# Each expert-row gather one unit later in GpSimd's order, and the neuron activations stored partition-major

## The chip, the cores and the metric

The kernel runs on one core of a Trainium2 chip. The metric is the device time of one execution in microseconds (us), lower is better. Before the change the median of three runs is 3444.47 us.

## What is computed

One layer of a hybrid backbone over 512 latent tokens of width 2048, with 256 context tokens. A token mixer (mLSTM heads and a convolution) comes first; the change does not touch it. Its second half is the PEER layer, and all of the change lies there:

```
def peer(h, w_query, sub_keys, u_emb, v_emb):
    q = (t @ w_query).reshape(T, PEER_HEADS, 2, PEER_HALF)
    s = jnp.einsum('thpk,pnk->thpn', q, sub_keys)
    s_val, s_idx = lax.top_k(s, PEER_TOPK)
    ...
    best, pos = lax.top_k(cand, PEER_TOPK)
    expert = ...            # 8 heads x 16 = 128 of 16384 experts for each token
    gate = jax.nn.softmax(best, -1)
    ub = jnp.take(u_emb, eb, axis=0)
    vb = jnp.take(v_emb, eb, axis=0)
    act = jax.nn.gelu(jnp.einsum('td,ted->te', tb, ub)) * gb
    return jnp.einsum('te,ted->td', act, vb)
```

Then comes a gated residual and a final RMSNorm. All data are float32.

## The kernel before, in words

Everything is written out by hand: five instruction streams (SyncE, GpSimd, ScalarE, VectorE, TensorE), each with its own order, and semaphores between them. Nothing is scheduled by a program.

PEER is computed in two ways at once. The first 384 tokens (TD) are computed densely: all 16384 experts, by matmuls. The last 128 tokens are computed sparsely: for slot n of 128, each of these tokens has its own expert, so one indirect DMA gathers 128 rows of 8 KB from `u_rows` (later from `v_rows`) into one of three buffers `rows_a`, `rows_b`, `rows_c` (n mod 3), and VectorE works on them.

The dense part has two stages of 128 units each.

- In the **neuron stage** unit u takes 1 MB of `u_emb` (128 experts), splits it into a high and a low part, and computes 384 activations for each of its 128 experts. SyncE loads the ring (four slots), ScalarE writes the high half (L1145), GpSimd the rest (`rest_half`, L807, two halves of 1024 columns for a unit), TensorE runs 48 matmuls (L2120). ScalarE applies Gelu (L1270) and stores the result to DRAM (`store_neurons`, L1249) with its own DMA queue. There are two split buffers, so the splits of unit u+2 are made while TensorE is in unit u and u+1.
- In the **sweep** each group of four stored units is loaded back (`weigh_load`, L648), multiplied by the gates of these experts (VectorE, L1971), split (L1326, L1975) and multiplied with `v_emb`.

The gates must first be turned into a table. From unit 44 (PRE) on, in six chunks of 12 units (units 44 to 115), TensorE runs *gate groups* between the neuron matmuls (L2498, four small matmuls for a group, 16 groups in a chunk). How many groups a unit has is in `GROUPS_AT = (0, 0, 2, 1, 2, 1, 2, 2, 1, 2, 1, 2)`: the first two units of a chunk have none, and the third (units 46, 58, 70, 82, 94 and 106) starts with one. VectorE makes the one-hot matrices of a group ahead of it (`onehots`, L1937, four instructions) and reduces its result behind it (`stage_group`, L1949). When a chunk is done, ScalarE stores its 4 MB to `gate_table` (L1321).

VectorE's order in this stretch ties the two halves together: dot product n of the sparse tokens (`dot`, L1819: a long instruction over 1920 columns and a short one over 128) stands between the one-hots of two units:

```
for unit in range(PRE, PRE + CHUNKS * CHUNK_UNITS):
    for _ in range(GROUPS_AT[(unit - PRE) % CHUNK_UNITS]):
        onehots(group)
        if group % 16:
            stage_group(group - 1)
        group += 1
    dot(unit - 3)
```

`dot(n)` first waits for gather n. TensorE waits for `onehots` at the head of each group (`pe.wait_ge(onehot_made, count)`). Before unit 44 VectorE has no such duty to TensorE but is busy with the top-16 searches of all heads, with dots among them.

GpSimd's order is the loop that the change edits: the splits of unit r - 16, then one gather (`gather_rows`, L827). Gather n waits until dot n - 3 has freed its buffer (`rows_used`), and while it waits the splits behind it wait too.

Of the kernel before, what the change touches and what calls it, by code (L numbers as in the profile page):

```python
# [58 lines left out]
SLOTS = PH * TOPK  # L59
BIG = 1e30  # L60
NEG = -3.0e38
U0 = 16
# [5 lines left out]
GROUP = 4  # L68
# [56 lines left out]
def hybrid_layer(nc, x, c, ctx_in, c_ctx, w_mod, b_mod, g_mix, g_ffn, w_in, w_gate, b_gate, g_mhn, conv_w, conv_b,  # L125
# [8 lines left out]
    neuron_dram = nc.dram_tensor("neurons", [NK, NK, TD], F32)  # L134
    x2_dram = nc.dram_tensor("x_after_mixer", [T, D], F32)

    with ExitStack() as ctx:
# [168 lines left out]
        neuron_out = tiny[:, 1952:1952 + 2 * TD].rearrange("p (s t) -> p s t", s=2)  # L306
# [191 lines left out]
        def _(sp):  # L498
# [147 lines left out]

            def weigh_load(group, s):
                sp.dma_start(weigh[:, s, 0, :].rearrange("p (a t) -> p a t", a=GROUP),  # L648
                             neuron_dram[bass.ds(group * GROUP, GROUP), :, :].rearrange("a p t -> p a t"))\
                  .then_inc(weigh_full[s], 16)  # L650
                sp.dma_start(weigh[:, s, 1, :].rearrange("p (c m) -> p c m", c=CHUNKS),
                             gate_dram[:, :, bass.ds(group * GROUP, GROUP), :].rearrange("c p a t -> p c (a t)"))\
                  .then_inc(weigh_full[s], 16)

            def sweep_loads(i, last=False):

                for k in range(8):
                    if k == 2 and last:
                        sp.wait_ge(rows_used, 2 * SLOTS)
                        sp.dma_start(x2_sparse, x2_dram[TD:T, :]).then_inc(x2s_loaded, 16)  # L660
                    if k in (2, 4) and not last:
                        sp.wait_ge(a_split_made, i * 2 + k // 2)
                        weigh_load(i * 2 + 1 + k // 2, k // 2 - 1)
                    v_load(i * 8 + k, i * 2 + k % 2, k)
# [4 lines left out]
            for s in range(2):  # L669
                weigh_load(s, s)  # L670
# [4 lines left out]
            for k in range(4, 8):  # L675
                if k % 2 == 0:
                    sp.wait_ge(a_split_made, k // 2 - 1)
                    weigh_load(k // 2, k // 2 - 2)
                v_load(k, k % 2, k)
# [19 lines left out]
        def _(pool):  # L699
# [103 lines left out]
            def rest_half(r, h):  # L803

                at = slice(h * 1024, (h + 1) * 1024)
                pool.wait_ge(hi_made, 2 * r + h + 1)
                nc.gpsimd.tensor_tensor(split[:, r % 2, 1, at].bitcast(F32R),  # L807
                                        ring[:, r % 4, :, :].rearrange("p k n -> p (k n)")[:, at],
                                        split[:, r % 2, 0, at], op=ALU.subtract).then_inc(split_made, 1)
# [7 lines left out]
            def gather_rows(n):  # L817

                if n == 0:
                    pool.wait_ge(split_used, 2 * U0)  # L820
                if n == 2:
                    pool.wait_ge(h2s_made, 3)
                if n < SLOTS and n % 32 == 0:
                    pool.wait_ge(idx_made, n // 32 + 1)
                if n >= 3:
                    pool.wait_ge(rows_used, n - 2)
                pool.indirect_dma_start(gathered_rows[n % 3], None, u_rows[:, :] if n < SLOTS else v_rows[:, :],  # L827
                                        bass.IndirectOffsetOnAxis(row_idx[:, n % SLOTS:n % SLOTS + 1], 0))\
                    .then_inc(gathered[n % 3], 16)

            for r in range(1, V0 + NK):
                rest_half(r, 0)
                rest_half(r, 1)
                if 0 <= r - (U0 + 2) < SLOTS:
                    gather_rows(r - (U0 + 2))
                for m in range(SLOTS):
                    if V0 + 3 + m - m // 8 == r:
                        gather_rows(SLOTS + m)
# [7 lines left out]
        def _(act):  # L846
# [133 lines left out]
            for j in range(PAIRED):  # L980
                for q in range(4):
                    r = 4 * j + q
# [79 lines left out]
            for n in range(4):  # L1062
                for q in range(4):
                    r = KV_R + 4 * n + q
# [181 lines left out]

            def store_neurons(n, s):
                act.wait_ge(gelu_made, n + 1)
                act.dma_start(neuron_dram[bass.ds(n, 1), :, :].rearrange("a p t -> p (a t)"), neuron_out[:, s, :])\  # L1249
                   .then_inc(neuron_stored[s], 16)  # L1250

            def next_hi(unit, q, h):
# [12 lines left out]
            def finish_neurons(unit, q, store=True, wait=True):  # L1265
                if store:
                    store_neurons(unit + (-1), (q + 1) % 2)
                if wait:
                    act.wait_ge(neuron_stored[q % 2], unit * 8 + (-8 * (q % 2)))
                nc.scalar.activation(neuron_out[:, q % 2, :], bank[:, 4 + q % 2, 0:TD], ACT.Gelu)\  # L1270
                    .then_inc(gelu_made, 1)
# [34 lines left out]
            group = 0  # L1306
# [36 lines left out]
            for k in range(8):  # L1343
                sweep_unit(k, k % 4, (0, 2) if k == 6 else (1, 3) if k == 7 else None)
                if k == 0:
                    store_neurons(NK - 1, 1)
                    for j in range(JD):
                        act.dma_start(x2_dense[:, j, :], x2_dram[j * P:(j + 1) * P, :]).then_inc(last_rows, 16)
                if k == 3:
                    act.wait_ge(nval_summed, 1)  # L1350
                    nc.scalar.activation(nval, nval, ACT.Gelu).then_inc(nval_gelu, 1)
                if k == 6:
                    act.wait_ge(act_made, 1)
                    for b in range(2):
                        act.wait_ge(neuron_stored[b], 16 * (NK // 2))
                    act.dma_start(g_final_row, g_final[:].partition_broadcast(P)).then_inc(last_rows, 16)
                    for i in range(LT):
                        act.dma_start(ga2_part[i], mod_dram[3 * D + i * NB:3 * D + (i + 1) * NB].partition_broadcast(P))\
                           .then_inc(last_rows, 16)
# [1265 lines left out]
```

## Time and profile before

| | |
|---|---|
| median of 3 runs | 3444.47 us (3440.73 to 3451.55) |
| the profiled execution's own time | 3448.69 us |
| its span | 3446.8 us |
| mean granted TensorE clock | 0.992 of full |
| TensorE busy with matmuls | 3374.7 us, 98% of the span |
| VectorE, GpSimd, ScalarE busy | 2144.5, 1849.8, 1186.6 us |
| neuron stage on TensorE | from about 1267 to 2383 us |
| sweep on TensorE | from about 2383 us to the end |

TensorE is the engine that is nearly always busy, so what counts is where it stands still, and for how long its clock is lower behind such a pause. Idle time of the other engines costs nothing in itself. In the rows further down, a number in square brackets is the idle time of the engine ahead of that row, with what ended it.

### The profile page before, as it was taken

To read this page: it belongs to the slowest core of one execution; us is meant where nothing else is said; L and a number is where in the kernel's file an instruction comes from. 1 tells how busy PE (TensorE), PEld (TensorE's weight loads), DVE (VectorE), ACT (ScalarE), POOL (GpSimd) and SP (SyncE) were. 2 spreads that over 40 slices of the span, in tenths; PEclk is the share of its full clock that TensorE was granted. 3 is DMA by queue.
4 is the path that set the end of the run, shared out by engine and by line. 5 is a ranking of instruction groups with operands and counts; after the bars stand their busy time and mean duration, and the time that the engine had idled before them with its cause. 6 is when DMAs were issued, how large, how long until landed. Compare 5 with 4: busy or idle time off the path is not lost.

```text
span 3446.8 us, 44031 instructions
## 1 busy us (share of the span) xinstructions
PE 3374.7 (98%) x16931; PEld 2934.1 (85%) x16931; DVE 2144.5 (62%) x3280; ACT 1186.6 (34%) x1632; POOL 1849.8 (54%) x904
## 2 busy tenths in 40 slices
PE   7999999999999999999999999999999999999998
PEld 4688888766788899999999999999788888888887
DVE  2388887746414759993766676654566565566556
ACT  3322221234123232233555555543223233232223
POOL 1210001213444445776666666666788788787875
PEclk8999999999999999999999999999999999999999
DMA  9656642565423236777677767778978878878972
GB/s 384 255 185 205 218 165 107 182 225 205 160 98 147 88 126 243 287 270 277 256 315 301 293 268 299 313 312 320 354 281 349 335 295 336 345 290 327 357 270 108
DMA packets 184618, 874.71 MB, mean 254 GB/s; under 512 B 16621, under 2 KB 77501, under 8 KB 97844
## 3 DMA queue, kind: packets, MB, share of 16 engines
q1 hardware_dynamic: 122160, 525.38, 41.3%
q0 software_dynamic: 38688, 281.15, 20.3%
q10 hardware_dynamic: 23652, 66.69, 5.1%
q8 instruction: 64, 1.05, 0.1%
q14 instruction: 54, 0.44, 0.0%
HBM read 803.78 MB, written 69.32 MB: 253 GB/s over the span
## 4 chain that ended last, share of the span: by engine, by line
PE 90%; DVE 5%; DMA 3%; POOL 1%; ACT 1%; issue 0%; ACTq 0%; SPq 0%; DVEq 0%; POOLq 0%
PE bank L2120 84%; PE bank L2381 2%; DMA ring<-in_w_mod 1%; PE bank L2498 1%; PE bank L2355 1%; DMA ring<-in_v_emb 1%; POOL low L765 1%; PE bank L2128 1%; PE bank L2481 0%; DVE low L1436 0%; DMA rows_b<-in_v_rows,small 0%; DVE b L1880 0%; POOL split L807 0%; PE bank L2445 0%; DVE gate_w L1654 0%
## 5 line engine op out<-in xcount | busy, mean ns | idle before, releaser
L807 POOL TENSOR_TENSOR split<-ring,split 128x1024 fp32r<-128x1024 f32 x544 | 1356.7, 2504 | 650.8 <-ACT split L1145 650.0
L2120 PE MATMUL bank<-h_hi,split 128*128 128x384 f32 (+1 forms) x4608 | 1220.7, 341 | 6.9 <-POOL split L807 5.8
L1145 ACT ACTIVATE split<-ring 128x1024 fp32r<-128x1024 f32 x544 | 573.9, 1060 | 1418.2 <-PE bank L2120 1257.4
L2120 PE MATMUL bank<-split,a_split 128*128 128x512 f32 x4608 | 1047.6, 390 | 3.9 <-DVE acc L1992 2.3
L2120 PEld LDWEIGHTS bank<-split,a_split 128*128 128x128 f32 x4608 | 865.6, 188 | 185.6 <-DVE acc L1992 2.7
L2120 PEld LDWEIGHTS bank<-h_hi,split 128*128 128x128 f32 x4608 | 838.6, 188 | 27.8 <-POOL split L807 6.9
L2120 PE MATMUL bank<-h_lo,split 128*128 128x384 f32 (+1 forms) x2304 | 784.8, 341 | 0.0
L2120 PEld LDWEIGHTS bank<-h_lo,split 128*128 128x128 f32 x2304 | 433.2, 188 | 9.5
L2120 PE MATMUL bank<-hT_hi,w_hi 128*128 128x512 f32 (+1 forms) x768 | 289.5, 377 | 5.3 <-POOL ring_lo L727 2.2
L2120 PE MATMUL bank<-hT_lo,w_hi 128*128 128x512 f32 (+1 forms) x768 | 287.0, 374 | 0.0
L2120 PE MATMUL bank<-hT_hi,ring_lo 128*128 128x512 f32 (+1 forms) x704 | 260.4, 370 | 0.0
L1949 DVE TENSOR_REDUCE b<-bank 128x512 f32<-128x1024 f32 x96 | 117.0, 1219 | 185.8 <-PE bank L2498 185.8
L727 POOL TENSOR_TENSOR ring_lo<-ring,w_hi 128x2048 fp32r<-128x2048 f32 x13 | 60.9, 4687 | 294.0 <-ACT w_hi L484 293.9
L1995 DVE TENSOR_TENSOR acc<-acc,bank 128x512 f32<-128x512 f32 x180 | 122.3, 683 | 150.0 <-PE bank L2120 150.0
L484 ACT ACTIVATE w_hi<-ring 128x2048 fp32r<-128x2048 f32 x44 | 84.4, 1917 | 342.3 <-PE bank L2120 326.7
L2120 PEld LDWEIGHTS bank<-hT_hi,w_hi 128*128 128x128 f32 x768 | 145.1, 189 | 40.9 <-issue 14.2
L2120 PEld LDWEIGHTS bank<-hT_lo,w_hi 128*128 128x128 f32 x768 | 145.1, 189 | 24.7
L1553 DVE SCALAR_TENSOR_TENSOR top<-top,conv_col 128x512 f32<-128x512 f32 x240 | 161.7, 747 | 0.0
L1937 DVE SCALAR_TENSOR_TENSOR onehot<-bank,expT,tiny 128x256 fp32r<-128x256 f32 x384 | 157.9, 472 | 0.0
L2120 PEld LDWEIGHTS bank<-hT_hi,ring_lo 128*128 128x128 f32 x704 | 132.3, 188 | 23.4
L2027 DVE SCALAR_TENSOR_TENSOR bank<-rows_b,small,bank 128x2048 f32<-128x2048 f32 x42 | 98.8, 2351 | 75.5 <-DMA rows_b<-in_v_rows,small 75.1
L2027 DVE SCALAR_TENSOR_TENSOR bank<-rows_c,small,bank 128x2048 f32<-128x2048 f32 x42 | 98.8, 2351 | 60.5 <-DMA rows_c<-in_v_rows,small 59.9
(318 smaller groups left out, 3858.2 us busy)
## 6 DMA issues: line engine op xcount, KB each, us to landing
ring<-in_u_emb SPq DMA_DIRECT2D x128, 1024.0 KB
ring<-in_v_emb SPq DMA_DIRECT2D x128, 1024.0 KB
ring<-in_w_mod SPq DMA_DIRECT2D x48, 1024.0 KB
ring<-in_w_in SPq DMA_DIRECT2D x44, 1024.0 KB
ring<-in_w_mod SPq DMA_DIRECT2D x64, 512.0 KB, 4.5
neurons<-tiny ACTq DMA_DIRECT2D x128, 192.0 KB
gate_table<-b ACTq DMA_DIRECT2D x6, 4096.0 KB, 15.1
weigh<-neurons SPq DMA_DIRECT2D x32, 768.0 KB
```

The source lines that it names most:

```text
L484: nc.scalar.activation(weight_slot(r).bitcast(F32R), weight_words(r), ACT.Copy).then_inc(whi_made, 1)
L727: nc.gpsimd.tensor_tensor(weight_rest(r).bitcast(F32R), weight_words(r), weight_slot(r), op=ALU.subtract).then_inc(wsplit_made, 1)
L765: nc.gpsimd.tensor_tensor(probT[:, 1, s, 0:hi], probT[:, 1, s, 0:hi], scoreT[:, s, 0:hi], op=ALU.mult).then_inc(p_back_made, 1)
L807: nc.gpsimd.tensor_tensor(split[:, r % 2, 1, at].bitcast(F32R), ring[:, r % 4, :, :].rearrange("p k n -> p (k n)")[:, at], split[:, r % 2, ...
L1145: nc.scalar.activation(split[:, q % 2, 0, at].bitcast(F32R), ring[:, q, :, :].rearrange("p k n -> p (k n)")[:, at], ACT.Copy)\
L1553: nc.vector.scalar_tensor_tensor(y, u, w, y, ALU.mult, ALU.add).then_inc(conv_step, 1)
L1937: last = nc.vector.scalar_tensor_tensor(onehot[:, grp % 2, s, 1:3, :].bitcast(F32R), iota_bank.unsqueeze(1).to_broadcast([P, 2, P]), expT[ ...
L1949: nc.vector.tensor_reduce(stage[:, :, at:at + 4].rearrange("p i t -> p t i"), parts, AX.X, ALU.add)\
L1995: nc.vector.tensor_tensor(part, part, src, ALU.add).then_inc(sum_free, 1)
L2027: nc.vector.scalar_tensor_tensor(sparse_bank, rows, act_s[:, m:m + 1], sparse_bank, ALU.mult, ALU.add)\
L2120: last = mm(out_, left[a].bitcast(F32R), right[b].bitcast(F32R), start=start and n == 0, stop=stop and n == 2)
L2381: last = mm(bank[:, 4 + n % 2, 0:HD + 1], probT[:, d, s, j * P:(j + 1) * P], v_aug[:, s, h, :], start=i == 0, stop=i == len(keys) - 1)
```

## The change

It has two parts. In the neuron stage gather n is issued behind the splits of unit n + 3, where it was behind those of unit n + 2 (in the sweep the gathers keep their places). And the activations are stored with the partition as the slowest dimension of the DRAM tensor: one store now writes 128 rows of 1536 bytes that lie 192 KB apart, where it wrote one contiguous block; one load reads 128 rows of 6144 bytes, where it read 512 of 1536.

```
             def weigh_load(group, s):
                 sp.dma_start(weigh[:, s, 0, :].rearrange("p (a t) -> p a t", a=GROUP),
-                             neuron_dram[bass.ds(group * GROUP, GROUP), :, :].rearrange("a p t -> p a t"))\
+                             neuron_dram[:, bass.ds(group * GROUP, GROUP), :])\
                   .then_inc(weigh_full[s], 16)
...
             for r in range(1, V0 + NK):
                 rest_half(r, 0)
                 rest_half(r, 1)
-                if 0 <= r - (U0 + 2) < SLOTS:
-                    gather_rows(r - (U0 + 2))
+                if 0 <= r - (U0 + 3) < SLOTS:
+                    gather_rows(r - (U0 + 3))
                 for m in range(SLOTS):
                     if V0 + 3 + m - m // 8 == r:
                         gather_rows(SLOTS + m)
...
             def store_neurons(n, s):
                 act.wait_ge(gelu_made, n + 1)
-                act.dma_start(neuron_dram[bass.ds(n, 1), :, :].rearrange("a p t -> p (a t)"), neuron_out[:, s, :])\
+                act.dma_start(neuron_dram[:, bass.ds(n, 1), :].rearrange("p a t -> p (a t)"), neuron_out[:, s, :])\
                    .then_inc(neuron_stored[s], 16)
```

GpSimd's order at the start of the neuron stage, before the change (L807 are the halves of the splits, two for a unit; L827 the gathers into the three buffers; x36 covers units up to 2, the 16 units of the query projection among them):

```order
L807 TENSOR_TENSOR split<-ring,split 128x1024 x36
L827 DMA rows_a<-in_u_rows,small 128x2048
L807 TENSOR_TENSOR split<-ring,split 128x1024 x2
L827 DMA rows_b<-in_u_rows,small 128x2048
L807 TENSOR_TENSOR split<-ring,split 128x1024 x2
L827 DMA rows_c<-in_u_rows,small 128x2048
```

The same place in the changed kernel:

```order
L807 TENSOR_TENSOR split<-ring,split 128x1024 x38
L827 DMA rows_a<-in_u_rows,small 128x2048
L807 TENSOR_TENSOR split<-ring,split 128x1024 x2
L827 DMA rows_b<-in_u_rows,small 128x2048
L807 TENSOR_TENSOR split<-ring,split 128x1024 x2
L827 DMA rows_c<-in_u_rows,small 128x2048
```

Two more halves, one unit, stand ahead of the first gather, and so ahead of each of the 128. At the turn to the sweep, GpSimd before the change (the last gather from `u_rows`, the first from `v_rows`):

```order
L827 DMA rows_a<-in_u_rows,small 128x2048
L807 TENSOR_TENSOR split<-ring,split 128x1024 x2
L827 DMA rows_b<-in_u_rows,small 128x2048
L807 TENSOR_TENSOR split<-ring,split 128x1024 x4
L827 DMA rows_c<-in_v_rows,small 128x2048
```

and in the changed kernel:

```order
L827 DMA rows_a<-in_u_rows,small 128x2048
L807 TENSOR_TENSOR split<-ring,split 128x1024 x2
L827 DMA rows_b<-in_u_rows,small 128x2048
L807 TENSOR_TENSOR split<-ring,split 128x1024 x2
L827 DMA rows_c<-in_v_rows,small 128x2048
```

The last gather of the neuron stage moved into the gap of two units that stood before the first gather of the sweep, whose place is unchanged. VectorE's order is the same in both kernels. At the head of the second chunk it is (L1819 are the instructions of dots 53 and 54, L1937 the one-hots of the first two groups of unit 58):

```order
L1819 ISA rows_c,small<-bank,rows_c 128x1920
L1819 ISA small 128x1
L1819 ISA rows_c,tiny<-small,rows_c 128x128
L1819 ISA tiny 128x1
L1819 ISA rows_a,small<-bank,rows_a 128x1920
L1819 ISA small 128x1
L1819 ISA rows_a,tiny<-small,rows_a 128x128
L1819 ISA tiny 128x1
L1937 SCALAR_TENSOR_TENSOR onehot<-bank,expT,tiny 128x256 x8
```

Nothing moved here; gather 54, for which the second dot waits, is issued a unit later on GpSimd.

## Rows read from the trace of the kernel before

**Rows 1.** The page, busy time of each engine and its share of the span.
```profile
PE 3374.7 (98%) x16931; PEld 2934.1 (85%) x16931; DVE 2144.5 (62%) x3280; ACT 1186.6 (34%) x1632; POOL 1849.8 (54%) x904
```

**Rows 2.** Waits of TensorE, 1250 us to the end: total us, times, longest.
```profile
PE bank L2120 <- POOL split L807: 7.1, 5, 2.2
PE bank L2120 <- DVE acc L1992: 2.3, 1, 2.3
```

**Rows 3.** Timeline of TensorE in the searches: start, us, instruction, [idle before <- what ended it].
```profile
1339.56 0.45 PE L2120 MATMUL bank<-h_hi,split 128*128 128x384 f32 x1 [1.92 <-POOL split L807]
...
1374.79 0.44 PE L2120 MATMUL bank<-h_hi,split 128*128 128x384 f32 x1 [1.67 <-POOL split L807]
...
1385.62 0.44 PE L2120 MATMUL bank<-h_hi,split 128*128 128x384 f32 x1 [2.22 <-POOL split L807]
```

**Rows 4.** Timeline of GpSimd ahead of the third of these pauses.
```profile
1382.24 0.96 POOL L827 DMA_INDIRECT rows_c<-in_u_rows,small  x1 [5.16 <-DVE tiny L1819]
1383.22 4.68 POOL L807 TENSOR_TENSOR split<-ring,split 128x1024 fp32r<-128x1024 f32 x2
```

**Rows 5.** Stretches behind two pauses (PEclk after the POOL column), and the second pause.
```profile
1387.00:1390.40 3.40, 3.40 (x13) 3.40 (x12) 3.40 (x19) 0.00 (x0) 2.94 (x3) 0.52 0.59 193
...
756.00:762.00 6.00, 5.28 (x6) 2.18 (x7) 0.90 (x4) 1.68 (x3) 0.00 (x0) 0.50 0.98 296
...
756.72 3.78 PE L2355 MATMUL bank<-low 128*128 128x512 f32 x4 [3.69 <-ACT low L1106]
```

**Rows 6.** Timeline of VectorE at unit 58: dot 54, its one-hots, dot 55.
```profile
1747.40 2.16 DVE L1819 CUSTOM_DVE_ANT_0 rows_a<-bank,rows_a 128x1920 f32<-128x1920 f32 x1 [2.40 <-DMA rows_a<-in_u_rows,small]
...
1749.69 3.22 DVE L1937 SCALAR_TENSOR_TENSOR onehot<-bank,expT,tiny 128x256 fp32r<-128x256 f32 x8
...
1764.98 2.16 DVE L1819 CUSTOM_DVE_ANT_0 rows_b<-bank,rows_b 128x1920 f32<-128x1920 f32 x1 [0.98 <-DMA rows_b<-in_u_rows,small]
...
1767.28 1.66 DVE L1937 SCALAR_TENSOR_TENSOR onehot<-bank,expT,tiny 128x256 fp32r<-128x256 f32 x4
```

**Rows 7.** Timeline of GpSimd and TensorE there: gather 55, first gate group of unit 58.
```profile
1749.35 0.96 POOL L827 DMA_INDIRECT rows_b<-in_u_rows,small  x1 [0.16 <-issue]
...
1762.10 0.63 PE L2498 MATMUL bank<-onehot 128*128 128x256 f32 x4
```

**Rows 8.** Timeline of VectorE and TensorE at unit 70: dot 67, first gate group.
```profile
1871.98 2.16 DVE L1819 CUSTOM_DVE_ANT_0 rows_b<-bank,rows_b 128x1920 f32<-128x1920 f32 x1 [0.46 <-DMA rows_b<-in_u_rows,small]
...
1869.62 0.64 PE L2498 MATMUL bank<-onehot 128*128 128x256 f32 x4
```

**Rows 9.** All six stores of 4 MB to gate_table: time from issue to landing.
```profile
DMA to landing us min/median/max: 15.0/15.1/16.9
```

**Rows 10.** Timeline of GpSimd and VectorE: gather 66 and dot 66, ahead of such a store.
```profile
1847.59 0.96 POOL L827 DMA_INDIRECT rows_a<-in_u_rows,small  x1 [0.15 <-issue]
...
1854.88 2.16 DVE L1819 CUSTOM_DVE_ANT_0 rows_a<-bank,rows_a 128x1920 f32<-128x1920 f32 x1 [2.36 <-DMA rows_a<-in_u_rows,small]
```

**Rows 11.** Timeline of three engines in mid-chunk: gather 62, dot 61, a gate group.
```profile
1811.43 0.95 POOL L827 DMA_INDIRECT rows_c<-in_u_rows,small  x1
...
1814.39 2.14 DVE L1819 CUSTOM_DVE_ANT_0 rows_b<-bank,rows_b 128x1920 f32<-128x1920 f32 x1
...
1825.62 0.64 PE L2498 MATMUL bank<-onehot 128*128 128x256 f32 x4
```

**Rows 12.** Timeline at the first chunk: GpSimd, short part of dot 42, first gate group.
```profile
1641.81 0.96 POOL L827 DMA_INDIRECT rows_b<-in_u_rows,small  x1
...
1651.82 2.39 POOL L807 TENSOR_TENSOR split<-ring,split 128x1024 fp32r<-128x1024 f32 x1 [0.71 <-ACT split L1145]
...
1648.07 2.08 DVE L1819 CUSTOM_DVE_ANT_0 rows_a<-small,rows_a 128x128 f32<-128x128 f32 x1
...
1654.58 0.64 PE L2498 MATMUL bank<-onehot 128*128 128x256 f32 x4
```

**Rows 13.** Who waited for the stores of the activations: total us, times.
```profile
  ACT tiny L1270: 23.7, 7
```

More of the change, by code:

```diff
@@ L648, in weigh_load @@
                 sp.dma_start(weigh[:, s, 0, :].rearrange("p (a t) -> p a t", a=GROUP),
-                             neuron_dram[bass.ds(group * GROUP, GROUP), :, :].rearrange("a p t -> p a t"))\
+                             neuron_dram[:, bass.ds(group * GROUP, GROUP), :])\
                   .then_inc(weigh_full[s], 16)
@@ L833, in _ @@
                 rest_half(r, 1)
-                if 0 <= r - (U0 + 2) < SLOTS:
-                    gather_rows(r - (U0 + 2))
+                if 0 <= r - (U0 + 3) < SLOTS:
+                    gather_rows(r - (U0 + 3))
                 for m in range(SLOTS):
@@ L1248, in store_neurons @@
                 act.wait_ge(gelu_made, n + 1)
-                act.dma_start(neuron_dram[bass.ds(n, 1), :, :].rearrange("a p t -> p (a t)"), neuron_out[:, s, :])\
+                act.dma_start(neuron_dram[:, bass.ds(n, 1), :].rearrange("p a t -> p (a t)"), neuron_out[:, s, :])\
                    .then_inc(neuron_stored[s], 16)
```

## The prediction

> **What bounds the kernel now.** I read the page first: TensorE runs matmuls in 98% of the span [rows 1]. A change to other engines can then only move the time where TensorE stands still. The waits of TensorE say how little there is to gain from 1250 us to the end, the stretch that holds both stages the change touches: 7.1 us behind GpSimd's splits, 2.3 us behind one VectorE copy in the sweep [rows 2]. Next come the timelines of the engines that the moved gather feeds, to see how much time lies between the arrival of a gather, the dot that uses it, the one-hots behind the dot, and the matmuls that need those. That is where a later gather can hurt, and the waits of before cannot show it, since nobody is late there yet. A difference of under 0.3% (10 us) I call no change.
>
> **Part 1: what the later gather frees.** In the searches VectorE is behind. GpSimd's gather waits for dot n - 3, and the split behind it comes late: gather 11 waited 5.16 us, to 1382.24, the split began at 1383.22 [rows 4], and TensorE's first matmul of unit 14 came at 1385.62 after 2.22 us of idling [rows 3]. Three such pauses make 1.92 + 1.67 + 2.22 = 5.8 us [rows 3]. Behind the third the granted clock was 0.52 for 3.4 us, the lower of its levels, 1.2 of 2.4 GHz [rows 5]; that costs 0.48 x 3.4 = 1.6 us more. With the gather a unit later, the split of unit 14 no longer stands behind gather 11; the split of unit 15 does, and it is ready at about 1383.2 + 2.4 = 1385.6. Without the pauses unit 15 would start one unit after unit 14. A unit is (1385.62 - 2.22) - 1374.79 = 8.6 us long [rows 3], so that is 1385.6 - 5.8 + 8.6 = 1388.4. The split is in time by 2.8 us. So I take back all of it: **-7.4 us**.
>
> **Part 2: what the later gather delays.** Every gather takes the place in GpSimd's order, and so about the time, that gather n + 1 has before. The place is paced by TensorE, one unit further on. I go through the places where VectorE has one-hots behind the dot.
>
> *Mid-chunk.* Dot 61 starts at 1814.39. Its gather now goes out where gather 62 did, at 1811.43 [rows 11]. From issue to the dot's start a gather takes 7.3 us where the dot was already waiting (1847.59 to 1854.88 [rows 10]), so dot 61 starts at 1818.7, 4.3 us late. Dot and one-hots take 1767.28 - 1764.98 + 1.66 = 3.96 us [rows 6]: ready at 1822.7, against a gate group at 1825.62 [rows 11]. There are 2.9 us to spare. In this way VectorE's idle time between groups is used up, at no cost.
>
> *First group, unit 46.* Dot 42's gather goes out at 1641.81 [rows 12]; by 7.3 us the dot starts at 1649.1, is done by 1651.4, and the one-hots by 1653.1, ahead of the gate group at 1654.58. If the gather lands over a microsecond later, its short part meets GpSimd's split, which begins at 1651.82 and lasts 2.39 us. The short part took 2.08 us where it met the split before it [rows 12] and ends with the split. The one-hots are then ready at 1654.2 + 1.7 = 1655.9, and TensorE waits 1.4 us. Between 0 and 1.4 I take **+0.7 us**.
>
> *Head of a chunk, units 58, 70, 82, 94 and 106.* This is the step that decides. A chunk's 4 MB store takes 15 us to land [rows 9], and it starts just before these units. Gather 54 came ahead of it and let dot 54 start at 1747.40. Gather 55, issued at 1749.35, ran beside the store, and dot 55 could start only at 1764.98, 15.6 us behind the issue [rows 6, 7]. Before the change this slow gather hurts nobody: the one-hots of unit 58 stand ahead of dot 55 and were begun at 1749.69 [rows 6]. After it, gather 54 has the slow place, and dot 54 stands ahead of these one-hots. So dot 54 starts at 1764.98, the one-hots are ready at 1764.98 + 3.96 = 1768.9, and TensorE wants them at 1762.10 [rows 7]: a wait of 6.8 us. At unit 70 the same sum is 1871.98 + 3.96 - 1869.62 = 6.3 us [rows 8]. I take 6.5 us at each of five places: **+32.5 us**. (The sixth store has no groups behind it.) Nothing takes it back: TensorE has no other work there in its order, and all that follows is paced by it. The next groups of the chunk are not late, since the gathers behind the wait either landed during it or are shifted with it.
>
> At these places GpSimd's split ended before the short part of the dot began, so 3.96 us stands without a collision. The Trainium skill (SBUF — State Buffer, "SBUF: two separate sides") has the port pair that VectorE and GpSimd share as an exclusive lock, under which the loser is blocked for the whole instruction. The 2.08 us of the short part agrees [rows 12]. By that rule a landing a microsecond or two off would add up to 1.8 us at each place, 9 us in all.
>
> *The clock behind these waits.* The trace has no pause of 6.5 us in this stage. Behind one of 2.22 us the clock was lower for 3.4 us (1.6 us lost), behind one of 3.69 us at 0.50 in a stretch in which TensorE worked 5.28 us (2.6 us lost) [rows 5]. Two of the three pauses of rows 3 left no lower clock, so the lower bound is 0. The new pauses are the longest, nearest to the second row; I take 2.2 us: 5 x 2.2 = **+11 us**.
>
> **Part 3: the turn to the sweep and the layout.** The last gathers land a unit later while VectorE has its copies to make; the pause of 2.3 us there [rows 2] hangs on a Gelu that ScalarE issues late behind its splits. I cost the move at 0, from -4 (the pause and its low clock go) to +4 (dot 127 holds up a copy). The store writes the same 128 rows of 1536 bytes. Its landing is waited for only 7 times, 23.7 us in all on ScalarE [rows 13], with no wait of TensorE for ScalarE in rows 2. The load has 128 long rows instead of 512 short ones, and TensorE waits for no load in the sweep. **0 us**, covered by loads and stores that are issued at least a unit ahead; without that cover each microsecond of a store's delay would show.
>
> **Sum.** -7.4 + 0.7 + 32.5 + 11 + 0 = +36.8 us. The profiled execution took 3448.69 us, 4.2 above the median shown; against its own time the sum gives 3485.5, and against the median of 3444.5 it gives 3481, my forecast.
>
> **The rivals.**
>
> *No wait at the heads of the chunks.* If gather 54 lands in some 7 us even beside the store, its dot starts at 1749.35 + 7.3 and its one-hots are ready at 1760.6, ahead of 1762.10. It decides at a landing that lets the dot start before 1762.10 - 3.96 = 1758.1, 8.8 us behind the issue. Then 32.5 and 11 fall away and -7.4 + 0.7 = -6.7 is left: 3438 us, not slower. Against it: dots 55 and 67 both started late behind a gather at exactly this place, and neither the store nor the loads beside it are moved. For it: the store may run differently if the activations' stores ahead of it in the same queue do.
>
> *The waits spread to mid-chunk.* Only 2.9 us lie between dot 61's one-hots and their group. If gathers land 2 to 3 us later than 7.3, or dots collide with splits, groups in mid-chunk wait as well, and each head of a chunk waits 8 us. Then 5 x 8 = 40, 5 x 2.9 = 14.5 of clock, 1.4 at unit 46 and nothing gained in the searches give +56: 3500 us; beyond it with more places.
>
> *The stores slow down.* Rows of a store now lie 192 KB apart. If landing took longer than the unit by which it is issued ahead (8.6 us), ScalarE's Gelu and the splits behind it would wait in every unit, 128 times: +128 us for each microsecond beyond. Today's waits are seven only [rows 13], so the landing would have to be several times as long. The Trainium skill (DMA: Bandwidth & Descriptors, "Latency and other measured facts") reports rates of about a half at row pitches of large powers of two; 192 KB is not one, and no row here shows this pitch.
>
> **How the numbers follow.** Forecast 0.80, no wait at the chunks 0.10, spread waits 0.07, slow stores 0.03. The range takes in the forecast's bounds: low, waits of 5 us and no lower clock, 25 - 7.4 - 4 = +14, or 3458; high, the second rival's 3500. It leaves out the first rival and the third, and what lies beyond 3500. Slower by over 0.3% holds in the forecast and in the last two rivals, less a little for small waits: 0.87. The first rival lies 0.2% below today's time: same 0.08, faster 0.05.
>
> **What would show it.** In the new profile: no wait of TensorE for GpSimd's split between 1330 and 1390; five waits of L2498 for VectorE's one-hots of 6 to 7 us, each with a VectorE idle of some 15 us for the DMA of `rows_a` ahead; a mean clock slightly lower; no new waits in the sweep. The forecast is wrong if L2498 has no such waits, if gathers 54 or 66 reach their dots in under 9 us, or if ScalarE waits for stores in most units.

## The result and the profile after

The changed kernel takes 3485.61 us in the median of 4 runs (3478.1 to 3488.2), against 3446.2 us for the kernel before over 4 runs that stood beside it. The ratio is 1.0111, with a 95% interval of 1.0088 to 1.0134: slower by about 1.1%. The profiled execution took 3478.1 us, the shortest of the four, with a span of 3476.2 us and a mean clock of 0.989.

Nothing on the page's first lines gives the place away. TensorE's share of the span fell by a point (compare [rows 1]); the number of packets fell by 12288 from 184618, which is the 16384 rows that the sweep's loads had less the 4096 that they have now.

```profile
PE 3376.9 (97%) x16931; PEld 2936.8 (84%) x16931; DVE 2133.6 (61%) x3280; ACT 1190.1 (34%) x1632; POOL 1847.7 (53%) x904
...
DMA packets 172330, 874.71 MB, mean 252 GB/s; under 512 B 16621, under 2 KB 61117, under 8 KB 85556
```

The waits of TensorE from 1250 us to the end do, beside those of [rows 2]:

```profile
PE bank L2498 <- DVE onehot L1937: 34.2, 6, 6.7
PE bank L2120 <- POOL split L807: 3.7, 2, 3.0
PE bank L2120 <- DVE acc L1995: 0.3, 1, 0.3
```

Six waits at L2498 for the one-hots make 34.2 us where there were none. The three pauses of the searches [rows 3] are gone: between 1250 and 1640 us TensorE waits for nobody. What is left behind the splits is at the turn to the sweep, with a longest wait of 3.0 us.

At unit 58 the changed kernel shows the chain link by link. First GpSimd issues gather 54, then VectorE starts dot 54 and makes the one-hots, then TensorE goes on (the timelines of the three engines):

```profile
1736.18 0.96 POOL L827 DMA_INDIRECT rows_a<-in_u_rows,small  x1
...
1751.77 2.16 DVE L1819 CUSTOM_DVE_ANT_0 rows_a<-bank,rows_a 128x1920 f32<-128x1920 f32 x1 [15.11 <-DMA rows_a<-in_u_rows,small]
...
1754.07 3.22 DVE L1937 SCALAR_TENSOR_TENSOR onehot<-bank,expT,tiny 128x256 fp32r<-128x256 f32 x8
...
1755.78 1.22 PE L2498 MATMUL bank<-onehot 128*128 128x256 f32 x4 [6.68 <-DVE onehot L1937]
```

Read it from below. TensorE was idle for 6.68 us and was let go by the one-hots, the first four of which end near 1755.7. They could not begin before dot 54, and dot 54 had waited 15.11 us for its gather, which was issued at 1736.18, 15.6 us before. [Rows 6, 7] show the same 15.6 us for gather 55. The slow place in GpSimd's order stayed where it was, and another gather now stands in it.

The clock behind that pause, in the stretches' columns of [rows 5]:

```profile
1749.20:1755.70 6.50, 0.00 (x0) 0.00 (x0) 3.93 (x9) 1.48 (x2) 3.30 (x2) 0.76 1.00 419
1755.80:1759.40 3.60, 3.60 (x13) 3.60 (x14) 3.60 (x6) 2.00 (x5) 0.00 (x0) 0.50 1.02 427
1759.50:1762.00 2.50, 2.50 (x16) 2.50 (x15) 2.50 (x8) 0.00 (x0) 0.00 (x0) 1.00 0.52 220
```

The granted clock fell to its lower level (1.2 of 2.4 GHz) while TensorE stood still, since the mean of the idle stretch is already 0.76. It stayed low for 3.6 us of work, which costs 1.8 us, and then rose. Behind the other four the clock was low for 3.6 to 3.9 us of work, so that the five places lost 9.3 us together.

Stretches of TensorE's own work add these up. The table is worked out from the starts of its matmuls in the traces: the first of the query projection, the first and the last of the gate groups, the first of the sweep. Each line reads from the point in the line above it.

| stretch, us | before | changed | difference |
|---|---|---|---|
| start to the query projection | 1063.0 | 1056.7 | -6.3 |
| to the first gate group (unit 46) | 591.6 | 584.6 | -7.0 |
| to the last gate group (unit 115) | 624.2 | 667.0 | +42.8 |
| to the sweep | 104.1 | 104.1 | 0.0 |
| sweep to the end | 1063.9 | 1063.8 | -0.1 |
| span | 3446.8 | 3476.2 | +29.4 |

The first line is no work of the change: nothing ahead of the query projection was edited, and in the traces of this case this stretch lies between 1056.7 and 1066.9 us, whatever the kernel. Without it the change costs 35.7 us in these two traces.

### The profile page after: what moved, and what is told of

Same layout as the page of the kernel before. It is cut to its first block, busy times and chain, and to the rows that moved or that the text cites. A ratio compares the mean times of both kernels' runs of the same rounds, so it can differ in the third digit from the quotient of the medians.

```text
span 3476.2 us, 44031 instructions
## 1 busy us (share of the span) xinstructions
PE 3376.9 (97%) x16931; PEld 2936.8 (84%) x16931; DVE 2133.6 (61%) x3280; ACT 1190.1 (34%) x1632; POOL 1847.7 (53%) x904
## 4 chain that ended last, share of the span: by engine, by line
PE 89%; DMA 6%; DVE 2%; POOL 2%; ACT 1%; issue 1%; ACTq 0%; DVEq 0%; SPq 0%; POOLq 0%
PE bank L2120 83%; DMA rows_a<-in_u_rows,small 2%; PE bank L2381 2%; DMA ring<-in_w_mod 2%; PE bank L2498 1%; DMA ring<-in_v_emb 1%; PE bank L2355 1%; POOL split L807 1%; POOL low L765 1%; PE bank L2128 1%; PE bank L2481 0%; DVE low L1436 0%; DMA rows_b<-in_v_rows,small 0%; PE bank L2445 0%; ACT split L1145 0%
## 5 line engine op out<-in xcount | busy, mean ns | idle before, releaser
L807 POOL TENSOR_TENSOR split<-ring,split 128x1024 fp32r<-128x1024 f32 x544 | 1355.7, 2501 | 726.1 <-ACT split L1145 725.6
L1819 DVE CUSTOM_DVE_ANT_0 rows_a<-bank,rows_a 128x1920 f32<-128x1920 f32 x43 | 92.8, 2157 | 157.8 <-DMA rows_a<-in_u_rows,small 157.0
L1937 DVE SCALAR_TENSOR_TENSOR onehot<-bank,expT,tiny 128x256 fp32r<-128x256 f32 x384 | 158.2, 476 | 0.0
L1949 DVE TENSOR_REDUCE b<-bank 128x512 f32<-128x1024 f32 x96 | 117.2, 1221 | 54.0 <-PE bank L2498 54.0
L1819 DVE CUSTOM_DVE_ANT_0 rows_b<-bank,rows_b 128x1920 f32<-128x1920 f32 x43 | 92.7, 2156 | 87.7 <-DMA rows_b<-in_u_rows,small 87.4
```

The source lines that it names most:

```text
L1819: last = nc.vector.tensor_tensor_reduce(out=rows, in0=h2_rows, in1=rows, scale=1.0, scalar=0.0, op0=ALU.mult, op1=ALU.add, accum_out=sums[ ...
L1937: last = nc.vector.scalar_tensor_tensor(onehot[:, grp % 2, s, 1:3, :].bitcast(F32R), iota_bank.unsqueeze(1).to_broadcast([P, 2, P]), expT[ ...
L1949: nc.vector.tensor_reduce(stage[:, :, at:at + 4].rearrange("p i t -> p t i"), parts, AX.X, ALU.add)\
```

## The experiments

Nine kernels ran, in three groups. In each group the kernel before ran beside them on the same chip, with a median of 3447.48, 3447.36 and 3449.65 us. All diffs are against the changed kernel, unless said.

**One half of the change each.** `gather_only` undoes the layout (the first and the third edit of the change, taken back), `layout_only` undoes the gathers' place:

```
-                if 0 <= r - (U0 + 3) < SLOTS:
-                    gather_rows(r - (U0 + 3))
+                if 0 <= r - (U0 + 2) < SLOTS:
+                    gather_rows(r - (U0 + 2))
```

> The gathers one unit later, the activations laid out as before. Theory (all of the loss comes from the gather's place): five waits of 6 to 7 us at L2498 for the one-hots, one of about 1 us at the first chunk, and a time like that of the changed kernel, ratio 1.010 to 1.012 to the kernel before. Rival (the new rows 192 KB apart in DRAM add to it or take from it): the ratio differs from the changed kernel's by over 0.003.

> The new layout alone, gathers in their old places. Theory: no wait of TensorE comes or goes in the neuron stage, ratio 0.998 to 1.002; the pause of 2.3 us at the turn to the sweep may move by a microsecond or two. Rival (stores with a row pitch of 192 KB land late): ScalarE's Gelu waits for stores more than 7 times and 24 us, ratio over 1.003.

The gathers alone: 3482.75 us, ratio 1.0095 (1.0080 to 1.0111), with six waits at L2498 of 33.7 us in all. The layout alone: 3445.49 us, ratio 0.9994 (0.9982 to 1.0006), no wait at L2498, and ScalarE waited for stores 7 times, 24.1 us, where it was 23.7 [rows 13]. The first ratio lies just under the 1.010 that was expected, with 1.010 inside its interval. The loss is the gathers' place, and the layout is not measurable in the whole time.

The trace of `layout_only` does differ from that of before at two places, which nearly cancel. The stretch from the query projection to the first gate group took 594.9 us instead of 591.6, with other pauses in the searches; the sweep took 1057.8 us instead of 1063.9, and 4 of these 6 us are the pause of 2.3 us at the turn and the lower clock behind it, which did not come. That the layout removed this pause is not shown: `late_in_searches` below has the same layout and the same order there, and its pause at the turn was 1.7 us.

**The changed kernel again**, beside others:

> The changed kernel once more, beside the others and on the same chip. If the forecast's account is right: six waits at L2498, 34 us in all within 1 us, and ratio 1.009 to 1.013.

3482.87 us, ratio 1.0100 (1.0084 to 1.0115), six waits of 33.9 us in all. Its stretch of gate groups took 667.4 us against 667.0 in the first trace.

**Without the big store.** `short_store` stores 128 KB for each chunk instead of 4 MB. It leaves out the rest of the gate table: the sweep loads as much as before, but the gates of the same four keys for every group.

```
-                             gate_dram[:, :, bass.ds(group * GROUP, GROUP), :].rearrange("c p a t -> p c (a t)"))\
+                             gate_dram[:, :, 0:GROUP, :].rearrange("c p a t -> p c (a t)"))\
...
-                    act.dma_start(gate_dram[chunk, :, :, :].rearrange("p i t -> p (i t)"),
-                                  stage.rearrange("p i t -> p (i t)")).then_inc(table_stored, 16)
+                    act.dma_start(gate_dram[chunk, :, 0:GROUP, :].rearrange("p i t -> p (i t)"),
+                                  stage[:, 0:GROUP, :].rearrange("p i t -> p (i t)")).then_inc(table_stored, 16)
```

> The changed kernel, but each chunk's store to the gate table writes only the rows of the first 4 of 128 keys (128 KB instead of 4 MB), and the sweep reads the gates of those 4 keys for every group; the rest of the table is left out. Theory (the gather at a chunk's head is slow because it runs beside the 4 MB store): dots 54 and 66 start 7 to 8 us behind their gathers' issue, the five waits of 6 to 7 us at L2498 are gone and with them the five stretches of lower clock, the small wait at the first chunk stays; time -6 to -8 us against the kernel before, ratio 0.997 to 0.999. Rival (the place in the chunk is slow by itself, as there the ring loads and the gathers come closest together): dots still start 12 us or more behind the issue and waits of over 3 us stay.

3443.06 us, ratio 0.9984 (0.9973 to 0.9995), within the expected ratios; the 4.4 us gained are fewer than the 6 to 8 expected. Gather 54 and dot 54 in its timeline:

```profile
1747.40 0.96 POOL L827 DMA_INDIRECT rows_a<-in_u_rows,small  x1 [0.15 <-issue]
...
1754.64 2.16 DVE L1819 CUSTOM_DVE_ANT_0 rows_a<-bank,rows_a 128x1920 f32<-128x1920 f32 x1 [6.81 <-DMA rows_a<-in_u_rows,small]
```

From issue to dot it takes 7.2 us instead of 15.6, in the same place of the order; dots 66, 78, 90 and 102 start 7.3 to 7.5 us behind their gathers' issue. So the rival, that this place is slow by itself, fell. Its waits of TensorE:

```profile
PE bank L2120 <- POOL split L807: 3.8, 3, 2.7
PE bank L2498 <- DVE b L1949: 2.0, 1, 2.0
PE bank L2498 <- DVE onehot L1937: 1.3, 1, 1.3
```

The five long waits went, with their stretches of lower clock, and the small one at the first chunk stayed, as expected. One wait of 2.0 us behind `stage_group` in mid-chunk was not expected: the cushion there is thin. With the store gone the later gathers even gain, so one unit of delay needs the store to do its harm.

**The other order on VectorE.** `dots_later` keeps the late gathers and moves the dots of units 44 to 115 one unit later too:

```
-            for n in range(PRE - 7, PRE - 3):
+            for n in range(PRE - 7, PRE - 4):
                 dot(n)
...
-                dot(unit - 3)
+                dot(unit - 4)
                 if (unit - PRE) % CHUNK_UNITS == CHUNK_UNITS - 1:
                     stage_group(group - 1)
-            for unit in range(PRE + CHUNKS * CHUNK_UNITS, NK - 2):
+            for unit in range(PRE + CHUNKS * CHUNK_UNITS - 1, NK - 2):
                 dot(unit - 3)
```

> The changed kernel, with VectorE's dots of units 44 to 115 one unit later in its own order as well (dot unit - 4 instead of unit - 3), so that the dot at the head of a chunk stands behind the one-hots of that unit. Theory (the loss is the order on VectorE, a dot ahead of one-hots, and the slow gather itself costs nothing): gathers 54 and 66 still take about 15 us, but no wait of TensorE at L2498 is over 0.5 us, and the gain in the searches stays; time -6 to -8 us, ratio 0.997 to 0.999 to the kernel before. Rival (GpSimd's gather n then waits for dot n - 3, which is a unit later too, and holds up the splits): waits of TensorE for splits appear in units 46 to 115.

3437.41 us, ratio 0.9967 (0.9955 to 0.9980): 10 us gained where 6 to 8 were expected. Its timelines at unit 58 show gather 54 as slow as ever, and TensorE not waiting for it:

```profile
1743.85 0.96 POOL L827 DMA_INDIRECT rows_a<-in_u_rows,small  x1
...
1756.61 0.64 PE L2498 MATMUL bank<-onehot 128*128 128x256 f32 x4
...
1759.06 2.16 DVE L1819 CUSTOM_DVE_ANT_0 rows_a<-bank,rows_a 128x1920 f32<-128x1920 f32 x1 [0.55 <-DMA rows_a<-in_u_rows,small]
```

15.2 us from issue to dot, but the gate group ran 2.45 us ahead of the dot, without a wait. The rival's waits for splits did not come: between 1640 and 2290 us GpSimd waited for VectorE 0.2 us in all. So the slow gather costs nothing by itself in this order. What costs is that one-hots which TensorE needs stand behind it in VectorE's order.

**Only five gathers back.** `five_back` tells which of the 128 decide:

```
+                heads = (54, 66, 78, 90, 102)
-                if 0 <= r - (U0 + 3) < SLOTS:
+                if 0 <= r - (U0 + 3) < SLOTS and r - (U0 + 3) not in heads:
                     gather_rows(r - (U0 + 3))
+                if r - (U0 + 2) in heads:
+                    gather_rows(r - (U0 + 2))
```

> The changed kernel, with five of its 128 moved gathers (54, 66, 78, 90 and 102, those whose dots stand ahead of the one-hots at the head of a chunk) back in their old places, each right behind the gather before it. Theory: only these five decide; their dots start before 1762 less 4 us, no wait of 6 us at L2498 is left, the 1.3 us at the first chunk stays; ratio 0.996 to 0.999. Rival (any five gathers of the slow stretch would do, and gather 55 or 56 now delays the second groups): waits of over 2 us at the second or third group of each chunk, ratio over 1.002.

3462.35 us, ratio 1.0049 (1.0033 to 1.0066). The theory missed. Of the rival, the late second groups and the ratio over 1.002 came; that any five gathers would do was not tried. The waits (lines are three further down in this kernel, L2501 is L2498 and L1952 is L1949):

```profile
PE bank L2501 <- DVE b L1952: 13.2, 5, 2.9
PE bank L2123 <- POOL split L807: 3.8, 3, 2.7
PE bank L2501 <- DVE onehot L1940: 1.3, 1, 1.3
```

The waits of 6 to 7 us are gone, but five of 2.5 to 2.9 us stand at the third group of each chunk, in its second unit with groups. There dot 55 starts late, for its gather, the reduction behind it is late too, and TensorE's group waits for that reduction (timelines of VectorE and TensorE):

```profile
1759.68 2.16 DVE L1822 CUSTOM_DVE_ANT_0 rows_b<-bank,rows_b 128x1920 f32<-128x1920 f32 x1 [4.28 <-DMA rows_b<-in_u_rows,small]
...
1763.55 1.22 DVE L1952 TENSOR_REDUCE b<-bank 128x512 f32<-128x1024 f32 x1
...
1764.91 0.71 PE L2501 MATMUL bank<-onehot 128*128 128x256 f32 x4 [2.60 <-DVE b L1952]
```

In the changed kernel VectorE, held up by dot 54, came to dot 55 only at 1758.34 and found its gather landed (no idle time ahead of the row), and so that gather cost nothing:

```profile
1758.34 2.15 DVE L1819 CUSTOM_DVE_ANT_0 rows_b<-bank,rows_b 128x1920 f32<-128x1920 f32 x1
```

Take the wait for gather 54 away and the next one shows. "Only these five decide" was wrong by at least one gather in each chunk; a kernel with that one put back as well was not run.

**The late place in the searches alone.** `late_in_searches` (new layout) and `searches_old_layout` (the same edit, with the layout of before):

```
-                if 0 <= r - (U0 + 3) < SLOTS:
+                if 0 <= r - (U0 + 3) < 30:
                     gather_rows(r - (U0 + 3))
+                if 30 <= r - (U0 + 2) < SLOTS:
+                    gather_rows(r - (U0 + 2))
```

> The changed kernel, but only gathers 0 to 29 stand one unit later; gathers 30 to 127 are back in their old places (gathers 29 and 30 follow each other). Theory (the two effects add up from separate stretches): the three pauses of the searches are gone, no waits at L2498; time -6 to -8 us against the kernel before, ratio 0.997 to 0.999. Rival (the pauses of the searches come from how far VectorE is behind, and are only moved to a later unit when the order changes): pauses of TensorE for splits come back between unit 20 and 45, ratio 0.999 to 1.001.

> Gathers 0 to 29 one unit later, the rest and the layout of the activations as before the change. Theory (the gain over the kernel before is the order alone): ratio 0.996 to 0.998, like the same kernel with the new layout (0.9968). Rival (part of that gain, about 2 us, is the layout's): ratio 0.998 or more.

3437.43 us, ratio 0.9968 (0.9957 to 0.9979), and 3434.45 us, ratio 0.9958 (0.9944 to 0.9971). In both traces no pause of TensorE is left between 1250 and 2400 us, and the stretch from the query projection to the first gate group takes 583.2 us against 591.6. The kernel with the old layout is no slower, so no gain of the layout is seen here either. Both kernels beat both kernels of the case, by slightly more than expected: the ratios stand just under 0.997 and 0.996. The trace accounts for 8.4 us of it; the medians say 10 to 15 us, and the trace of `layout_only`, in which this stretch took 594.9 us, shows that the searches' pauses vary in the old order from one execution to the next. How much of the rest is that variation was not settled.

**Twice the dose.** `two_later` has `U0 + 4`:

> The changed kernel, with the gathers of the neuron stage two units later than before instead of one. Theory (a gather's arrival at VectorE, less a cushion of about 3 us in mid-chunk, goes straight into TensorE's waits): VectorE's cushion is gone everywhere, some 35 to 40 waits at L2498, mostly of 6 to 7 us and at the heads of the chunks about 12 us, 229 us in all by stepping through VectorE's order with the old gathers' arrival times; with up to 1.8 us of lower clock for each, ratio 1.065 to 1.09. Rival (only the store of 4 MB makes a gather late enough): no waits in mid-chunk, five waits of 15 us or less, ratio under 1.03.

3780.59 us, ratio 1.0974 (1.0955 to 1.0992), above the range expected. The first two rows of its waits:

```profile
PE bank L2498 <- DVE b L1949: 175.2, 24, 7.9
PE bank L2498 <- DVE onehot L1937: 83.5, 6, 15.5
```

There are 30 waits at L2498, 258.7 us in all, where 35 to 40 with 229 us were expected. Six belong to one-hots, at the heads of the six chunks: 6.8 us in the first, and 15.2 to 15.5 us in the other five, where about 12 were expected. The other 24, of 6.9 to 7.9 us, belong to the reductions behind earlier groups. The rival, that only the store makes a gather late enough, fell. The stretch of gate groups grew by 311 us (935.3 against 624.2); the mean clock of the whole execution is 0.959, since within a chunk a pause comes at every second unit, five in each chunk, and each is followed by slow work. The two kernels differ by one number in one line, and the step from one unit to two costs eight times what the step from none to one did.

## Why the prediction was right

Direction, place and mechanism held, and the time lay 5 us from the forecast. Of the terms, the clock was put 1.7 us too large and the gain in the searches about 1 us too small.

- *What the later gather frees.* -7.4 us was forecast. The three pauses are gone, and the stretch up to the first gate group is 7.0 us shorter although it now ends with a new wait of 1.26 us. So some 8.3 us were freed; in `dots_later`, which has no such wait, it was 8.4.
- *Mid-chunk.* The forecast had 2.9 us to spare at dot 61. No wait came there. VectorE's waits for TensorE between 1640 and 2280 us fell from 185.8 to 51.8 us, its waits for the gathers rose from 17.2 to 181.1 us. That cushion was there to be spent once, as `two_later` shows.
- *First group.* Between 0 and 1.4 us, taken at 0.7: it was 1.26 us, near the upper end. The 7.3 us taken from issue to dot were too few here: gather 42 went out at 1627.12 and dot 42 started at 1635.82, 8.7 us later, after waiting for it. So the forecast's condition was met, and the short part of the dot ran into GpSimd's split: the split began at 1637.13 and lasted 2.40 us, the short part began at 1637.91 and took 1.77 us, ending with the split, where the short part of dot 53 took 0.29 us with no split beside it. The one-hots came at 1639.61. The Trainium skill (SBUF — State Buffer, "SBUF: two separate sides") has the loser wait for the whole of the other instruction, and these rows agree.

```profile
1627.12 0.96 POOL L827 DMA_INDIRECT rows_a<-in_u_rows,small  x1
...
1637.13 2.40 POOL L807 TENSOR_TENSOR split<-ring,split 128x1024 fp32r<-128x1024 f32 x1 [0.72 <-ACT split L1145]
...
1637.91 1.77 DVE L1819 CUSTOM_DVE_ANT_0 rows_a<-small,rows_a 128x128 f32<-128x128 f32 x1
...
1641.31 0.74 PE L2498 MATMUL bank<-onehot 128*128 128x256 f32 x4 [1.26 <-DVE onehot L1937]
```

- *Heads of the chunks.* 5 x 6.5 = 32.5 us was forecast; the five waits make 34.2 - 1.3 = 32.9 us, and VectorE idled 14.7 to 15.1 us for the gather ahead of each. Taking the start of dot 55 before the change as the start of dot 54 after it worked because the whole traffic at that place stayed. `short_store` shows that the store is the cause, `dots_later` that VectorE's order is the other half of it.
- *The clock.* 5 x 2.2 = 11 us was forecast. The pauses cost 1.8 to 1.95 us of slow work each, 9.3 us in all. The term was a fifth too large: the clock had fallen some 3 us before each pause ended, so that half of the slow time cost nothing. In the second rival the forecast has 2.9 us of clock for each head of a chunk, for which no row is given.
- *The turn to the sweep and the layout.* 0 was forecast. The sweep took 1063.8 against 1063.9 us, and `layout_only` is at 0.9994. The pause there went from 2.3 us behind a copy to 3.0 us behind a split, inside the bounds; in the trace of `layout_only` it was gone altogether, which is the lower bound of -4.

Without the stretch ahead of the query projection the sum of +36.8 us stands against 35.7 us in the traces. The repeated measurement, 1.0100 of 3447.36 us, gives +34.5, with 29 to 40 for its interval. The rival in which the store does not slow the gather fell with the first trace, and so did that of slow stores (ScalarE waited for stores 7 times, 24.1 us). The spread of waits to mid-chunk did not come with one unit, and came with two.

## What to carry to other kernels

When a transfer is issued later, it can take over the arrival time that its successor in the queue had, as it did here. Read that time from the trace for every instance, the worst above all: here five of 128 gathers ran beside a large store and ahead of one-hots that TensorE needed, one in each chunk but the first, and `five_back` shows the next of each chunk late as well. Then ask what stands behind the waiting instruction on its engine. A slow transfer cost nothing here until an instruction that another engine needed stood behind its consumer; moving the consumer by the same step kept the gain and gave nothing back (ratio 0.9967). And a margin that covers one step need not cover two: the second unit cost eight times the first.

## What the runs showed of the hardware

A gather of 128 rows of 8 KB took 7.2 to 7.5 us from its issue to its use at the heads of the chunks in `short_store`, and 15.2 to 15.6 us in the changed kernel, beside a store of 4 MB issued on ScalarE's queue some 3 us ahead of it. The packet records of the two traces divide this for gather 54: its first row began 4.0 us behind the issue without the store and 6.3 us with it, and from there its rows took 2.8 us without and 8.4 us with it. In the 16 us from 1736 us, with that store under way, its queue q10 had most of the engines' time:

```profile
q10 hardware_dynamic: 235, 3.33, 56.0%
q1 hardware_dynamic: 185, 1.38, 20.5%
q0 software_dynamic: 182, 1.36, 20.2%
```

The gathers are on q0, the ring loads on q1. Rows here hold the packets, the MB and the share of the 16 engines. By the same records a packet of the store is 32 KB and occupied an engine for 1.36 us, one of the gather or of the ring loads is 8 KB and took 0.31 us. The Trainium skill (DMA: Bandwidth & Descriptors, "Queues, rings and completion order") has each engine go round the queues that have work, a whole packet at a time. Shares in which the queue with the largest packets gets the most agree with that in kind; that its packets are those counted by the profile is not shown, and no run varied the packet size alone.

Activations stored in rows 192 KB apart landed as fast as in one block: from issue to the end of the last packet 2.6 us in the median, against 2.7 us before, and the waits for them were 24.1 and 23.7 us, 7 times each. And 4096 rows of 6 KB in place of 16384 rows of 1.5 KB in the sweep's loads changed no time that could be measured (ratio 0.9994 with the layout alone, 0.9982 to 1.0006).
